# Expert weights of a mixture-of-experts layer: six 2 MB pieces in long runs, or twelve 1 MB pieces in rows of 128

### What does this kernel compute?

```python
D_MODEL = 2048; N_EXPERTS = 32; TOP_K = 2; D_EXPERT = 512
proj = x @ w_in                                  # q, k, v, u
h = layer_norm(ALPHA * x + merged @ w_out)       # merged: attention and state-space mixer

def expert_block(args):
    xi, e = args                                 # xi: the rows that chose expert e
    hid = jax.nn.silu(xi @ w_gate[e]) * (xi @ w_up[e])   # (2048 x 512) each
    return hid @ w_down[e]                               # (512 x 2048)

ple = jax.nn.sigmoid(h @ ple_w_gate) * (p @ ple_w_proj)
x_new = layer_norm(ALPHA * h + moe + ple)
```

### What does the change do?

Gate and up of an expert (2048 x 512 each) were viewed as 2 halves x 128 partitions x 8 adjacent rows, so that one partition receives 8 adjacent rows, 16 KB in one run, and a piece is half a matrix (2 MB). They become 16 blocks of 128 rows, one row (2 KB) per partition and block, and a piece is four blocks (1 MB). Down (512 x 2048) was 2 halves x 128 partitions x 2 adjacent rows (16 KB); it becomes 4 blocks of 128 rows, one row of 8 KB per partition, one block per piece. The ring keeps its size and has 12 slots of 1 MB in place of 6 of 2 MB; 12 loads and 12 counts per expert take the place of 6. The transposes of activations take adjacent columns in place of strided ones. The number and shapes of matmuls stay. In the expert layer the order in which TensorE takes gate and up alternates by 1 MB instead of 2 MB.

```diff
-    RUN = D // 2 // P
-    wg_v, wu_v = (w[0].rearrange("e (h p c) f -> p e h c f", h=2, c=RUN) for w in (w_exp_gate, w_exp_up))
-    wd_v = w_exp_down[0].rearrange("e (h p c) n -> p e h c n", h=2, c=2)
+    wg_v = w_exp_gate[0].rearrange("e (k p) f -> p e k f", p=P)
+    wu_v = w_exp_up[0].rearrange("e (k p) f -> p e k f", p=P)
+    wd_v = w_exp_down[0].rearrange("e (j p) n -> p e j n", p=P)
...
-        NEW = 6
-        NGU = 4
-        e_ring = sb("e_ring", [P, 2 * NEW, D])
+        NEW = 3 * FE * D // (P * D)
+        e_ring = sb("e_ring", [P, NEW, D])
...
-                piece = e_ring[:, 2 * s:2 * s + 2, :]
-                if s < NGU:
-                    src = (wg_v, wu_v)[s % 2][:, ds(e, 1), s // 2, :, :]
-                    dst = piece.rearrange("p (a b) n -> p a (b n)", a=1).rearrange("p a (k f) -> p a k f", f=FE)
+                if s < 8:
+                    src = (wg_v, wu_v)[s % 2][:, ds(e, 1), 4 * (s // 2):4 * (s // 2) + 4, :]
+                    dst = e_ring[:, s, :].rearrange("p (a k f) -> p a k f", a=1, k=4)
                 else:
-                    src = wd_v[:, ds(e, 1), s - NGU, :, :]
-                    dst = piece.rearrange("p (a b) n -> p a b n", a=1)
+                    src = wd_v[:, ds(e, 1), s - 8, :]
+                    dst = e_ring[:, s:s + 1, :]
                 sp.dma_start(dst, src).then_inc(ew_landed[s], 16)
...
-                if m % 2:
-                    expert_piece(0, 0, (m - 4) // 2, True)
+                expert_piece(0, 0, m - 4, True)
...
-                act.wait_ge(ew_used, b * NEW + NGU)
+                act.wait_ge(ew_used, b * NEW + 8)
...
-                    mm = pe.transpose(bank[:, 1 + c // 4, (c % 4) * P:(c % 4 + 1) * P],
-                                      x_exp.rearrange("r (p c) -> r c p", c=RUN)[:, c, :], ident[:])
+                    mm = pe.transpose(bank[:, 1 + c // 4, (c % 4) * P:(c % 4 + 1) * P], x_exp[:, c * P:(c + 1) * P], ident[:])
...
-                for s in range(NGU):
+                for s in range(8):
                     pe.wait_ge(ew_landed[s], b * 16 + 16)
-                    w = e_ring[:, 2 * s:2 * s + 2, :].rearrange("p b (k f) -> p (b k) f", f=FE)
-                    for c in range(RUN):
+                    w = e_ring[:, s, :].rearrange("p (k f) -> p k f", k=4)
+                    for kk in range(4):
+                        k = 4 * (s // 2) + kk
                         for h in range(2):
...
-                for half in range(2):
-                    pe.wait_ge(ew_landed[NGU + half], b * 16 + 16)
-                    for c in range(2):
-                        for n in range(2):
-                            for h in range(2):
-                                mm = pe.matmul(bank[h * B:(h + 1) * B, 3 + n, :], hidT[:, c, half, :],
-                                               e_ring[:, 2 * (NGU + half) + c, h * DH2 + n * 512:h * DH2 + (n + 1) * 512],
-                                               start=(half == 0 and c == 0), stop=(half == 1 and c == 1))
+                for j in range(FC):
+                    pe.wait_ge(ew_landed[8 + j], b * 16 + 16)
+                    for n in range(2):
+                        for h in range(2):
+                            mm = pe.matmul(bank[h * B:(h + 1) * B, 3 + n, :], hidT[:, j % 2, j // 2, :],
+                                           e_ring[:, 8 + j, h * DH2 + n * 512:h * DH2 + (n + 1) * 512],
+                                           start=(j == 0), stop=(j == FC - 1))
                     mm.then_inc(ew_used, 1)
```

More of the change, by code:

```diff
@@ L1264, in expert @@
                 gu = bank[:, 0, :].rearrange("p (g n) -> p g n", g=2)
-                for s in range(NGU):
+                for s in range(8):
                     pe.wait_ge(ew_landed[s], b * 16 + 16)
-                    w = e_ring[:, 2 * s:2 * s + 2, :].rearrange("p b (k f) -> p (b k) f", f=FE)
-                    for c in range(RUN):
+                    w = e_ring[:, s, :].rearrange("p (k f) -> p k f", k=4)
+                    for kk in range(4):
+                        k = 4 * (s // 2) + kk
                         for h in range(2):
-                            mm = pe.matmul(gu[h * B:(h + 1) * B, s % 2, :], xT_exp[:, c, s // 2, :], w[:, c, h * FH:(h + 1) * FH],
-                                           start=(s == 0 and c == 0), stop=(s >= 2 and c == RUN - 1), skip_group_check=True)
+                            mm = pe.matmul(gu[h * B:(h + 1) * B, s % 2, :], xT_exp[:, k % 8, k // 8, :], w[:, kk, h * FH:(h + 1) * FH],
+                                           start=(s == 0 and kk == 0), stop=(k == KC - 1), skip_group_check=True)
                     mm.then_inc(ew_used, 1)
@@ L1278, in expert @@
                 for c in range(2):
-                    mm = pe.transpose(bank[:, 5, c * P:(c + 1) * P], hid[:].rearrange("r (p c) -> r c p", c=2)[:, c, :], ident[:])
+                    mm = pe.transpose(bank[:, 5, c * P:(c + 1) * P], hid[:, c * P:(c + 1) * P], ident[:])
                 mm.then_inc(hidT_ready, 1)
```

### What did one profiled run look like?

The page is one execution under the profiler, slowest core; times in us unless marked ns, Lnnn a source line. Parts: engine busy times, 40 slices in busy tenths (PEclk is TensorE's granted clock), DMA queues, the critical chain, the costliest instruction groups (busy, mean ns, idle before and its releaser), DMA issues.

```text
span 1812.2 us, 22890 instructions
## 1 busy us (share of the span) xinstructions
PE 1511.8 (83%) x8676; PEld 967.4 (53%) x8676; DVE 531.5 (29%) x1000; ACT 160.4 (9%) x321; POOL 242.2 (13%) x380
## 2 busy tenths in 40 slices
PE   5896988889999868988898898897798797798773
PEld 3664755557777756554454454454454354454341
DVE  6858777777410152001010010010010010010106
ACT  3011111011300020000000000000000000000001
POOL 3628444460000021000000000000000000000003
PEclk9998998989999958999998998999999999999996
DMA  6695455443359417899999999999999999999973
GB/s 169 162 223 129 115 125 132 116 114 118 102 177 307 153 50 266 324 417 401 408 419 396 410 414 404 409 402 415 411 386 418 400 402 419 410 410 417 409 270 144
DMA packets 204417, 533.39 MB, mean 294 GB/s; under 512 B 23296, under 2 KB 171872, under 8 KB 175392
## 3 DMA queue, kind: packets, MB, share of 16 engines
q1 hardware_dynamic: 187552, 487.79, 71.1%
q0 software_dynamic: 3712, 27.26, 6.6%
q10 hardware_dynamic: 13120, 17.90, 3.3%
HBM read 498.91 MB, written 34.01 MB: 294 GB/s over the span
## 4 chain that ended last, share of the span: by engine, by line
DMA 47%; PE 33%; DVE 11%; SPq 4%; issue 4%; POOL 1%; ACT 0%; DVEq 0%; ACTq 0%; POOLq 0%
DMA e_ring<-in_w_exp_up_dram 41%; PE bank L981 14%; PE bank L1271 8%; SPq L581 3%; DMA w_ring<-in_w_in_dram 2%; DVE e_ring L1474 2%; DMA e_ring<-in_w_exp_down_dram 2%; PE bank L1202 2%; PE bank L1132 2%; PE bank L1023 1%; PE bank L1290 1%; DVE e_ring L1478 1%; PE bank L1255 1%; SPq L553 1%; PE bank L992 1%
## 5 line engine op out<-in xcount | busy, mean ns | idle before, releaser
L1271 PE MATMUL bank<-e_ring,xT_exp 128*64 128x256 f32 x4096 | 495.9, 402 | 144.5 <-DMA e_ring<-in_w_exp_gate_dram 109.3
L1271 PEld LDWEIGHTS bank<-e_ring,xT_exp 128*64 128x64 f32 x4096 | 304.2, 145 | 347.0 <-DMA e_ring<-in_w_exp_gate_dram 132.4
L981 PE MATMUL bank<-xT,w_ring 128*128 128x288 f32 x1024 | 265.8, 419 | 5.1 <-DMA w_ring<-in_w_in_dram 4.4
L1290 PE MATMUL bank<-e_ring,hidT 128*64 128x512 f32 x1024 | 229.5, 600 | 18.6 <-DVE hidT L1753 16.5
L981 PEld LDWEIGHTS bank<-xT,w_ring 128*128 128x128 f32 x1024 | 198.2, 196 | 66.6 <-issue 7.9
L981 PE MATMUL bank<-hT,w_ring 128*128 128x288 f32 x896 | 221.8, 408 | 0.0
L1748 DVE TENSOR_TENSOR hid<-bank,sig_exp 128x256 f32<-128x256 f32 x32 | 13.6, 425 | 626.5 <-ACT sig_exp L932 626.5
L981 PEld LDWEIGHTS bank<-hT,w_ring 128*128 128x128 f32 x896 | 170.2, 191 | 46.2
L1290 PEld LDWEIGHTS bank<-e_ring,hidT 128*64 128x64 f32 x1024 | 69.8, 137 | 156.2 <-issue 119.5
L728 POOL DMA_INDIRECT e_ring<-expert_rows_out,idx x6 | 5.6, 929 | 1076.1 <-ACT all_stored_mark L757 1074.6
L1759 DVE COPY rows<-bank 128x512 f32<-128x512 f32 x32 | 22.1, 692 | 224.0 <-PE bank L1290 224.0
(11 more groups left out here) (298 smaller groups left out, 1148.3 us busy)
## 6 DMA issues: line engine op xcount, KB each, us to landing
e_ring<-in_w_exp_gate_dram SPq DMA_DIRECT2D x64, 2048.0 KB, 24.0
e_ring<-in_w_exp_up_dram SPq DMA_DIRECT2D x64, 2048.0 KB, 25.7
e_ring<-in_w_exp_down_dram SPq DMA_DIRECT2D x64, 2048.0 KB, 25.9
w_ring<-in_w_in_dram SPq DMA_DIRECT2D x32, 1024.0 KB, 6.2
expert_rows_out<-hT POOLq DMA_DIRECT2D x11, 1536.0 KB, 12.3
w_ring<-in_w_out_dram SPq DMA_DIRECT2D x16, 1024.0 KB, 7.0
w_ring<-in_w_ple_gate_dram SPq DMA_DIRECT2D x16, 1024.0 KB, 24.5
w_ring<-in_ssm_w_glu_dram SPq DMA_DIRECT2D x4, 1024.0 KB, 5.0
```

Source lines behind the costliest of these rows:

```text
L981: last_mm = pe.matmul(out, weights(k), moving[:, k, :], start=(k == 0), stop=(k == n - 1))
L1271: mm = pe.matmul(gu[h * B:(h + 1) * B, s % 2, :], xT_exp[:, c, s // 2, :], w[:, c, h * FH:(h + 1) * FH], start=(s == 0 and c == 0), stop=( ...
L1290: mm = pe.matmul(bank[h * B:(h + 1) * B, 3 + n, :], hidT[:, c, half, :], e_ring[:, 2 * (NGU + half) + c, h * DH2 + n * 512:h * DH2 + (n + ...
```

### How fast was the old version?

| | before |
|---|---|
| median of 3 runs | 1812.62 us (1809.89 to 1813.9) |
| profiled execution, time | 1813.9 us |
| profiled execution, span | 1812.2 us |
| TensorE matmul busy | 1511.8 us (83%) |
| VectorE busy | 531.5 us (29%) |
| ScalarE busy | 160.4 us (9%) |
| main DMA queue (q1) | 187552 packets, 487.79 MB, 71.1% of 16 engines |
| HBM read / written | 498.91 MB / 34.01 MB |

### Did it help?

The kernel now needs 3.4% more time.

| | before | after |
|---|---|---|
| median | 1811.26 us (4 runs, 1809.08 to 1813.9) | 1873.47 us (4 runs, 1869.59 to 1876.54) |
| ratio | | 1.0339, 95% interval 1.0321 to 1.0357 |
| profiled span | 1812.2 us | 1870.0 us |
| packets on q1 | 187552 | 313504 |

The change makes the kernel 62 us slower. The time is lost in the expert stage and nowhere else. Loads of the second expert begin at 755.9 us before and at 753.3 us after; the wait for the last piece of down ends at 1752.3 and at 1813.4 us. That is 996 us against 1060 us for the same 31 experts. (The profiled spans differ by 58 us and not by 64, as the parts ahead of the stage and behind it were 6 us shorter in this execution.)

What follows compares the result with a forecast made beforehand. The prediction took transfers to bound the expert stage, with DMA engines full. From 1812.6 us, shorter runs add 46 and the shorter last piece takes off 2.5, giving about 1856 us, range 1815 to 1880.

Steps and rivals of the forecast that it cites:

- the expert stage is bound by transfers and TensorE has slack: From about 755 to 1752 us: DMA engines fully busy (share 1.02, 408 GB/s), tensor engine busy 672 of 800 us.
- The price of a run: Expert-stage transfers: 7.5 ns per run on one engine, from a straight line through 27 ns (512 B) and 632 ns (16 KB).
- the cost of the shorter runs: Thirty-one experts after the first: gate and up +52 us at about 383 GB/s, down +4; entered as +46.
- the cut of 10 us: Expert stage: +52 and +4 us lowered to +46, since the price rests on a small difference.
- The gain of 2.5 us from the shorter last piece: Kernel's end: TensorE's 5.35 us after the last 2 MB of down lands would halve, -2.5 us.
- The forecast's way to the other side: Expert stage: per-run cost overlaps data, finer ring closes gaps, 428 GB/s held; some 30 us less, about 1785; faster: 0.12.

### Why the forecast held, and where its size was off

The forecast was 1856 us, 44 us over the kernel before, and the kernel took 62 us more.

- That the expert stage is bound by transfers and TensorE has slack: this held. Between 800 and 1600 us the DMA engines stayed full (share 1.02 before, 1.05 after), and TensorE's busy time fell from 672 to 648 us.
- The main cause of the loss is the number of contiguous runs. The same 487.8 MB went in 313504 packets instead of 187552, and 800 to 1600 us fell from 408 to 383 GB/s. With six 2 MB loads kept and only the rows changed the kernel took 1869.1 us; with DRAM read as before and the runs cut to 2 KB only in the destination, 1864.6 us; with twelve loads but runs of 8 KB, 1821.9 us; the kernel before took 1810.9 us beside them. So neither the number of loads nor the order of reading DRAM can be the main cause.
- The price of a run, 7.5 ns on one engine, had been taken from the 512 B runs of the `w_ple_gate` loads. Over the whole kernel it held: the kernels with 2 KB runs lost 7.5 to 7.9 ns per additional packet and engine, those with 8 and 4 KB 6.4 and 6.9 ns (uncertain by about 3 and 2 ns). That it came so close was partly luck. The price rested on the difference between 415 and 408 GB/s, and the rounding of these two alone lets it lie anywhere from 6.5 to 8.8 ns. The two durations it was drawn from, 27 ns for 512 B and 632 ns for 16 KB, were both off: in the packet records of the expert stage the medians are 33 and 613 ns. At 8, 4 and 2 KB a packet took 314, 162 and 88 ns, so eight of 2 KB took 704 ns where one of 16 KB took 613. This is 13 ns for each additional run, more than the time lost, as records overlap: without loads of `w_ple_gate` the DMA share was 1.04 with 2 KB runs and 1.01 before. In the last expert the pace of gate and up fell from 428 to 387 GB/s, which is 9 ns per additional run, while the forecast had it fall from 415 to 383. Whether this time goes in the DMA engine or in the memories behind it, no run separates.
- The step that failed is a term of the sum, the cost of the shorter runs: 56 us had been worked out (52 for gate and up, 4 for down) and cut to 46 only because the price rested on a small difference. The rows of the changed kernel with the loads of before cost 58.2 us. The sum as worked out was nearer; the cut of 10 us had no row behind it.
- The gain of 2.5 us from the shorter last piece: TensorE's work after the last landing did shrink, from 5.35 to 3.63 us, 1.7 us. Half the matmuls were left, but the time did not halve, as they ran at a lower granted clock: 0.56 from that landing on, mostly the lower of the two levels (1.2 and 2.4 GHz), against 0.68 in the kernel before. No gain of the twelve pieces is seen in the time: the change has a ratio of 1.0339, the same rows in six pieces 1.0331, and the intervals overlap. Whether 192 more loads cost anything of their own is left open; it would be a few microseconds.
- The forecast's way to the other side, a finer ring that closes gaps and holds the pace of 428 GB/s, had no gaps to close. Before the change too the DMA share was 1.00 or more in every 20 us from 760 to 1740 us. That pace, read between two pieces, was that of long runs almost alone. The average was lower in part because other traffic with short runs shares the engines: from 800 to 1740 us, packets of 512 B took 6% of the engines' time for 4% of the bytes, and packets of 4 KB took 4% for 3%. (The 30 us that this way was given is the sum against 415 GB/s alone; against 408 it would be 45.) The mix of runs is not all of it, as two stretches of the kernel before show (the last two columns are DMA share and GB/s):

```profile
800.00:820.00 20.00, 17.86 (x150) 11.41 (x148) 3.23 (x7) 1.58 (x3) 0.00 (x0) 1.00 1.01 428
1320.00:1340.00 20.00, 19.11 (x119) 10.62 (x117) 1.12 (x2) 1.01 (x2) 0.00 (x0) 1.00 1.00 371
```

Both are full, and neither has a packet of 512 B. In the second, the 4 KB packets of the experts' rows took 10% of the time in place of 3%, and the 16 KB packets themselves took 700 ns in the mean in place of 614. Why they slowed down there is left open.

The Trainium skill, "DMA: Bandwidth & Descriptors", section "Why small descriptors are slow (HBM only)", says that each packet costs a fixed few cycles beside its data, about 3 of them. The kind of price agrees with these runs; as an estimate from that page and its beats of 32 bytes, a 2 KB packet of 64 beats would lose 3 parts in 67, 4.5%, and a 16 KB one 0.6%. The measured size is larger: gate and up lost 9.6% of their rate (387 against 428 GB/s). The same page, section "Specifications", gives 512 B as the least transfer for full rate. The trace does not agree: 2 KB runs reached 387 GB/s where 16 KB runs reached 428, and a 512 B packet took 33 ns, which on 16 engines is some 250 GB/s.

### What carries over to other kernels?

When the DMA engines are full in the windows view, count contiguous runs, not loads: with bytes and load sizes unchanged, every additional run cost 6 to 9 ns of its engine's time here, so 2 KB rows cost gate and up a tenth of their rate (387 against 428 GB/s), while runs of 8 KB cost the stage 1.5% (402 against 408 GB/s). A run is cut by whichever side breaks first, source or destination: cutting the destination alone cost 54 us, cutting the source 58. Where a product sums over a dimension, its order is free, and giving each partition adjacent rows makes the runs longer; the transposes of strided columns that it needs took 292 ns each in the mean in place of 284. Finer pieces brought nothing here, where the engines never ran dry; and where the chain of waits shifts blame to the issuing queue or TensorE, look at the DMA share before believing it.

### What did the runs show of the hardware that was not expected?

With 2 KB runs the issue of a load on SyncE grew from 333 ns to 2.3 us in the median (gate, twelve pieces; up to 12.2 us), and with six pieces of 2 KB rows to 2.7 us (up to 14.8 us). At the same time a gate load landed sooner after its issue: 14.6 and 20.9 us against 24.0. The queue appears to hold a limited number of runs and to hold up the issuer beyond it; no run tested this by itself. No cost of it is seen here: between 800 and 1600 us the DMA share was 1.05 in both kernels.
